# Depthwise convolution inside a GLU projection: who builds the Toeplitz weights, and where the phase products and the convolution stand

## What was changed

The Toeplitz builds move from GpSimd to VectorE, and those of the blocks in the loop are split in two pieces of two operations each. The first two blocks' builds move from the loading of the constants to the end of the passes for tiles 7 and 8. In the loop the two halves of `to_phases` stand one GLU part apart, and `conv` of a block follows the third GLU part of the next block. The halo tile's statistics, scaling and transposes are placed one by one. The evictions of the phase products and of the convolution are all on ScalarE (before, half were on VectorE). The layer norm's subtraction moves from GpSimd, where it was done for all 8 blocks at once, to VectorE beside the multiplication, and half of the evictions behind the layer norm move from VectorE to ScalarE.

```diff
--- before.py
+++ after.py
@@ -517,8 +517,6 @@
             glu_load(3)
             S.dma('pool', mb[:, :, :], masks_d, writes=['mb'])
             for i in range(2):
-                tbuild(i)
-            for i in range(2):
                 state_load(i)
             S.dma('sp', bones, bones_d, writes=['bones'])
             S.dma('sp', smask, smask_d, writes=['smask'])
@@ -588,10 +586,10 @@
             if n + 2 < 8:
                 state_load(n + 2)
 
-        def tbuild(n):
+        def tbuild(n, qs=(0, 1, 2, 3)):
             w4n = w4[:, 144 * n:144 * n + 144]
-            for q in range(4):
-                S.op('pool', lambda e: e.tensor_tensor(out=v3(tpw[n % 2][q], 36), in0=mkap(dmask[:, 0:1], [[0, 36], [1, 32]]), in1=mkap(w4n[:, 36 * q:36 * q + 1], [[1, 36], [0, 32]]), op=ALU.mult),
+            for q in qs:
+                S.op('dve', lambda e: e.tensor_tensor(out=v3(tpw[n % 2][q], 36), in0=mkap(dmask[:, 0:1], [[0, 36], [1, 32]]), in1=mkap(w4n[:, 36 * q:36 * q + 1], [[1, 36], [0, 32]]), op=ALU.mult),
                      ['dmask', 'w4'], ['tp%d_%d' % (n % 2, q)])
 
         def to_phases(n, half):
@@ -602,10 +600,7 @@
                 for f in range(4):
                     S.op('pe', lambda e: e.matmul(PS[bk][32 * f:32 * f + 32, 0:264], lhsT=identb[:, 32 * q:32 * q + 32], rhs=uph[hi][:, f, :], start=True, stop=True, skip_group_check=True),
                          ['uph%d' % hi, 'identb'], [PSK[bk]])
-                if q2 == 0:
-                    S.op('act', lambda e: e.copy(out=uP[ui][:, q, :], in_=PS[bk][:, 0:264]), [PSK[bk]], ['uP%d_%d' % (ui, q)])
-                else:
-                    S.op('dve', lambda e: e.tensor_copy(out=uP[ui][:, q, :], in_=PS[bk][:, 0:264]), [PSK[bk]], ['uP%d_%d' % (ui, q)])
+                S.op('act', lambda e: e.copy(out=uP[ui][:, q, :], in_=PS[bk][:, 0:264]), [PSK[bk]], ['uP%d_%d' % (ui, q)])
 
         def conv(n):
             ui = n % 2
@@ -622,10 +617,7 @@
                     q = 2 * hf + q2
                     b_ = vecP[:, 0, 4 * n + q:4 * n + q + 1]
                     src_ = PS[bk][:, 256 * q2:256 * q2 + 256]
-                    if q2 == 0:
-                        S.op('act', lambda e: e.activation(out=yP[:, n, q, :], in_=src_, func=AF.Identity, bias=b_), [PSK[bk], 'vecP'], [yk])
-                    else:
-                        S.op('dve', lambda e: e.tensor_scalar(out=yP[:, n, q, :], in0=src_, scalar1=b_, scalar2=None, op0=ALU.add), [PSK[bk], 'vecP'], [yk])
+                    S.op('act', lambda e: e.activation(out=yP[:, n, q, :], in_=src_, func=AF.Identity, bias=b_), [PSK[bk], 'vecP'], [yk])
                 yh = yP[:, n, 2 * hf:2 * hf + 2, :]
                 if n == 0 and hf == 0:
                     S.op('act', lambda e: e.activation(out=v3(yss, 2), in_=yh, func=AF.Square), [yk], ['yss'])
@@ -634,8 +626,6 @@
                     S.op('act', lambda e: e.activation(out=v3(sqt, 2), in_=yh, func=AF.Square), [yk], ['sqt'])
                     S.op('dve', lambda e: e.tensor_tensor(out=v3(ysum, 2), in0=yh, in1=v3(ysum, 2), op=ALU.add), [yk, 'ysum'], ['ysum'])
                     S.op('dve', lambda e: e.tensor_tensor(out=yss, in0=sqt, in1=yss, op=ALU.add), ['sqt', 'yss'], ['yss'])
-            if n + 2 < 8:
-                tbuild(n + 2)
 
         def conv_out(n):
             u_, uk = u2[n % 2], 'u2%d' % (n % 2)
@@ -675,9 +665,10 @@
                 scales[ti + 2] = tile_stats(ti + 2)
             if ti in (1, 4):
                 warm(10)
-            if ti < 9:
-                for n, part in GLU_AT.get(ti, ()):
-                    glu(n, part)
+            for n, part in GLU_AT.get(ti, ()):
+                glu(n, part)
+            if ti in (7, 8):
+                tbuild(ti - 7)
         S.alias(['uP%d_%d' % (i, f) for i in range(2) for f in range(4)], ['hb_b'])
         S.alias(['y%d' % n for n in range(4)] + ['yS'], XBK[0:4])
         glu(0, 2)
@@ -691,45 +682,65 @@
         glu_load(5)
         glu(2, 2)
         conv(0)
-        to_phases(1, 0)
-        conv_out(1)
-        to_phases(1, 1)
         glu_end(2)
         S.alias(['y%d' % n for n in range(4, 8)], XBK[0:4] + ['uph2'])
         S.dma('sp', convs_d[:, 0:26, :], state_d.rearrange("(s r) c -> s r c", r=30)[:, 4:30, :], writes=['convs'])
         ht = [NFIRST]
 
-        def halo_norm():
-            tile_norm(ht[0])
-            if ht[0] + 2 < len(tiles):
-                tile_load(ht[0] + 2)
+        hscale = []
+
+        def halo_stats():
+            if ht[0] < len(tiles):
+                hscale.append(tile_stats(ht[0]))
+
+        def halo_scale():
+            if hscale:
+                hscale.pop()()
+                if ht[0] + 2 < len(tiles):
+                    tile_load(ht[0] + 2)
 
         def halo_T():
             tile_T(ht[0])
             ht[0] += 1
-            if ht[0] < len(tiles):
-                halo_norm()
-
-        halo_norm()
+
+        halo_stats()
+        halo_scale()
         for n in range(3, 8):
+            two = n % 2 == 0
+            if n == 3:
+                to_phases(1, 0)
             glu(n, 0)
+            if n == 3:
+                conv_out(1)
+                to_phases(1, 1)
+            tbuild(n - 1, (0, 1))
+            conv_out(n - 1)
+            if two:
+                halo_T()
+                halo_stats()
             to_phases(n - 1, 0)
-            conv_out(n - 1)
-            if n % 2 == 0:
+            glu(n, 1)
+            if two:
+                halo_scale()
+            tbuild(n - 1, (2, 3))
+            if n == 3:
+                conv(1)
+            if not two:
                 halo_T()
             to_phases(n - 1, 1)
-            glu(n, 1)
-            if n % 2 == 1:
+            if not two:
+                halo_stats()
+            glu(n, 2)
+            glu_end(n)
+            if two:
                 halo_T()
-            conv(n - 1 if n > 3 else 1)
-            glu(n, 2)
-            if n == 3:
-                conv(2)
-            glu_end(n)
-            if n % 2 == 0:
-                halo_T()
+                halo_stats()
+            halo_scale()
+            conv(n - 1)
             if n == 3:
                 S.alias(['Wq', 'Wqb'], ['gluw2', 'gluw3'])
+            if n == 7:
+                tbuild(7)
             if n == 4:
                 glu_load(6)
                 qkv_load(2, 'q')
@@ -809,13 +820,10 @@
             S.op('dve', lambda e: e.scalar_tensor_tensor(out=rsd, in0=PS[4][:, 0:256], scalar=1.0 / 1024, in1=sqt[:, 0:256], op0=ALU.mult, op1=ALU.subtract), [PSK[4], 'sqt'], ['yss'])
             ln_root(rsd, 'yss')
 
-        def ln_sub(n):
+        def ln_norm(n):
             yk = 'y%d' % n
-            S.op('pool', lambda e: e.tensor_tensor(out=yP[:, n, :, :], in0=yP[:, n, :, :], in1=mkap(mu[:, 0:1], [[0, 4], [1, 256]]), op=ALU.subtract), [yk, 'ysum'], [yk])
-
-        def ln_mul(n):
-            yk = 'y%d' % n
-            S.op('dve', lambda e: e.tensor_tensor(out=yP[:, n, :, :], in0=yP[:, n, :, :], in1=mkap(rsd[:, 0:1], [[0, 4], [1, 256]]), op=ALU.mult), [yk, 'yss'], [yk])
+            for t, key, op in ((mu, 'ysum', ALU.subtract), (rsd, 'yss', ALU.mult)):
+                S.op('dve', lambda e: e.tensor_tensor(out=yP[:, n, :, :], in0=yP[:, n, :, :], in1=mkap(t[:, 0:1], [[0, 4], [1, 256]]), op=op), [yk, key], [yk])
 
         yB = ab(YR, 8192).rearrange("p (n q m) -> p n q m", n=8, q=4)
 
@@ -836,7 +844,11 @@
                     for q in range(4):
                         S.op('pe', lambda e: e.matmul(PS[bk][32 * q:32 * q + 32, 256 * f2:256 * f2 + 256], lhsT=identb[:, 32 * f:32 * f + 32], rhs=yB[:, n, q, 0:256], start=True, stop=True, skip_group_check=True),
                              ['y%d' % n, 'identb'], [PSK[bk]])
-                S.op('dve', lambda e: e.tensor_copy(out=mkap(cT[:, n, 520 * fh:520 * fh + 1], [[260, 2], [1, 256]]), in_=v3(PS[bk][:, :], 2)), [PSK[bk]], ['cT%d_%d' % (n, fh)])
+                dst = mkap(cT[:, n, 520 * fh:520 * fh + 1], [[260, 2], [1, 256]])
+                if fh == 0:
+                    S.op('act', lambda e: e.copy(out=dst, in_=v3(PS[bk][:, :], 2)), [PSK[bk]], ['cT%d_%d' % (n, fh)])
+                else:
+                    S.op('dve', lambda e: e.tensor_copy(out=dst, in_=v3(PS[bk][:, :], 2)), [PSK[bk]], ['cT%d_%d' % (n, fh)])
 
         def ln_sample():
             sq, s2, m_, r_ = sqt[:, 0:128], sqt[:, 128:160], sqt[:, 160:176], sqt[:, 176:192]
@@ -1174,7 +1186,7 @@
             i = lctr[0]
             lctr[0] += 1
             if i < 8:
-                ln_mul(i)
+                ln_norm(i)
             if 1 <= i <= 8:
                 ln_silu(i - 1)
             if 2 <= i <= 9:
@@ -1203,8 +1215,6 @@
                         ln_sample()
                     if qi == 3:
                         ln_mean()
-                        for n in range(8):
-                            ln_sub(n)
                     if qi >= 4:
                         ln_step()
                 if qi % 4 == 3:
```

## The computation

```python
def conv_branch(u, u_past, w_dw, b_dw, ln_g, ln_b, w_pw, b_pw):
    uc = jnp.concatenate([u_past, u], axis=1)
    y = lax.conv_general_dilated(uc, w_dw[:, None, :], window_strides=(1,), padding='VALID',
                                 dimension_numbers=('NWC', 'WIO', 'NWC'),
                                 feature_group_count=D_CONV) + b_dw      # width 31, 1024 channels
    y = jax.nn.silu(layer_norm(y, ln_g, ln_b))
    return y @ w_pw + b_pw, uc[:, -(CONV_WIDTH - 1):]

def decoder_layer(...):
    h = rms_norm(x, g_mix)
    z = h @ w_in                              # [glu | q | k | v | gate_conv | gate_attn]
    glu = z[..., :o1] + b_glu
    u = glu[..., :D_CONV] * jax.nn.sigmoid(glu[..., D_CONV:])
    ...                                       # q, k, v, rotary, three dilated window attentions
    conv_out, new_conv = conv_branch(u, u_past, w_dw, b_dw, ln_g, ln_b, w_pw, b_pw)
    attn_out = o_att.reshape(N, L, ATT_OUT) @ w_o_att
    x = x + (gate_conv * conv_out + gate_attn * attn_out) @ w_out
    hf = rms_norm(x, g_ffn)
    x = x + (jax.nn.silu(hf @ w_gate) * (hf @ w_up)) @ w_down
```

## Baseline

| what | value |
|---|---|
| time, median of 3 runs | 2117.54 us (2115.16 to 2216.35) |
| the profiled execution: time, span of its slowest core | 2115.18 us, 2113.6 us |
| TensorE matmuls busy | 2014.0 us (95%) |
| VectorE busy | 750.6 us (36%) |
| ScalarE busy | 446.7 us (21%) |
| GpSimd busy | 173.7 us (8%) |
| chain of waits: TensorE's share, VectorE's, ScalarE's | 91%, 3%, 2% |

### One profiled run, no edit

How to read it: one execution, slowest core, us unless ns; L and a number is a source line. 1 busy time by engine, 2 the same in 40 slices (tenths; PEclk the granted TensorE clock), 3 DMA queues, 4 the chain that set the end, 5 groups by cost and what they waited for, 6 DMA issues and landing times.

```text
span 2113.6 us, 34933 instructions; the slowest of 8 cores (2109.8 to 2113.6 us)
## 1 busy us (share of the span) xinstructions
PE 2014.0 (95%) x13541; PEld 1261.1 (60%) x13630; DVE 750.6 (36%) x1187; ACT 446.7 (21%) x826; POOL 173.7 (8%) x166
## 2 busy tenths in 40 slices
PE   6878879999999999999999999999999999999997
PEld 3545545665554566666788656556565565565653
DVE  4566564222232322222225141441423414324126
ACT  4444445332223311111004100000000000000013
POOL 0554140000000000000000000000000000000000
PEclk9988899999999999999999999999999999999999
DMA  9615234249678695983571738558476355343323
GB/s 245 119 53 123 52 81 102 74 100 157 108 135 144 108 200 92 179 156 68 96 172 22 145 61 143 99 98 149 73 137 109 62 108 95 60 88 72 67 59 143
DMA packets 48360, 230.13 MB, mean 109 GB/s; under 512 B 9693, under 2 KB 22093, under 8 KB 32813
## 3 DMA queue, kind: packets, MB, share of 16 engines
q0 software_dynamic: 28128, 137.84, 39.2%
q1 hardware_dynamic: 20070, 90.06, 15.9%
HBM read 349.99 MB, written 59.99 MB: 194 GB/s over the span
## 4 chain that ended last, share of the span: by engine, by line
PE 91%; DVE 3%; ACT 2%; issue 2%; DMA 2%; SPq 0%; DVEq 0%; ACTq 0%; POOLq 0%
PE ps L125 91%; DVE arena L125 3%; ACT arena L125 2%; DMA arena<-xext 1%; DMA arena<-wglu 1%; ACT L125 0%; DMA y<-arena 0%; SPq L142 0%; DVEq L85 0%; ACTq L85 0%; SPq L85 0%; POOLq L85 0%
## 5 line engine op out<-in xcount | busy, mean ns | idle before, releaser
L125 PE MATMUL ps<-arena 128*128 128x348 bf16 (+10 forms) x13541 | 2014.0, 316 | 85.6 <-DVE arena L125 49.4
L125 PEld LDWEIGHTS ps<-arena 128*128 128x128 bf16 (+2 forms) x13630 | 1261.1, 101 | 838.1 <-issue 129.7
L125 DVE TENSOR_TENSOR arena<-ps,arena 128x512 f32<-128x512 f32 (+5 forms) x729 | 413.2, 569 | 910.8 <-PE ps L125 716.1
L125 ACT ACTIVATE arena<-ps 128x348 f32<-128x348 f32 (+3 forms) x284 | 132.5, 476 | 1072.8 <-PE ps L125 1071.7
L125 ACT ACTIVATE arena<-arena 128x1 f32<-128x1 f32 (+8 forms) x183 | 125.1, 691 | 183.0 <-DVE arena L125 149.1
L125 DVE SCALAR_TENSOR_TENSOR arena<-ps,arena 128x348 f32<-128x348 f32 (+4 forms) x74 | 46.7, 631 | 282.6 <-PE ps L125 273.7
L125 DVE TENSOR_TENSOR arena<-arena 128x348 bf16<-128x348 f32 (+9 forms) x179 | 126.5, 713 | 33.9 <-ACT arena L125 19.3
L125 POOL TENSOR_TENSOR arena<-arena 128x1152 bf16<-128x1152 bf16 (+1 forms) x40 | 102.9, 2603 | 98.9 <-PE ps L125 78.8
L125 ACT COPY arena<-ps 128x512 bf16<-128x512 bf16 (+7 forms) x141 | 82.7, 601 | 114.9 <-PE ps L125 113.2
L125 DVE SCALAR_TENSOR_TENSOR arena<-arena 128x2048 bf16<-128x2048 f32 (+5 forms) x36 | 83.3, 2314 | 37.8 <-ACT arena L125 34.9
L125 ACT CAST arena<-ps 128x384 bf16<-128x384 f32 (+1 forms) x88 | 43.0, 489 | 185.1 <-PE ps L125 183.0
(11 more groups left out here) (19 smaller groups left out, 51.2 us busy)
## 6 DMA issues: line engine op xcount, KB each, us to landing
arena<-wgu POOLq DMA_DIRECT2D x44, 1024.0 KB, 9.0
arena<-wgate POOLq DMA_DIRECT2D x16, 1408.0 KB, 17.7
arena<-w_down POOLq DMA_DIRECT2D x11, 2048.0 KB, 28.4
arena<-xext SPq DMA_DIRECT2D x19, 1024.0 KB
arena<-wqkv POOLq DMA_DIRECT2D x8, 2048.0 KB, 20.2
kso<-ck SPq DMA_DIRECT2D x16, 1022.0 KB
vso<-cv SPq DMA_DIRECT2D x16, 1022.0 KB
arena<-wglu POOLq DMA_DIRECT2D x8, 1024.0 KB, 13.7
```

What stands on the lines that cost most here:

```text
L125: self.q[eng].append(lambda e, meth=meth, a=a, kw=kw, s=s: getattr(e, meth)(*a, **kw).then_inc(s, 1))
```

## On the chip

Change in run time: -0.95%.

The changed kernel is faster by 1%: the ratio of its times to those of the kernel before is 0.9905 (95% interval 0.9889 to 0.9921), 2095.5 us against 2116.5 us. The forecast was 2086 us, within 2064 to 2108 us.

The account below looks back on a forecast made before the run. The prediction took TensorE to bound the kernel: 35 us less between 82 and 350 us, about 4 us more ahead of it, 31 us less in sum, so 2086 us, 8 times in 10 between 2064 and 2108.

Parts of the forecast that it names:

- Most of the 29.4 us of waiting before the phase products: In the loop, before the 128x264 products: the largest part of TensorE's idle time, 29.4 us, shrinks with a GLU part between pairs.
- 25 us of waiting go and 20 stay, the clock rises to 0.92, and the stretch takes 35 us less: Between 82 and 350 us: of 45.2 us idle some 25 go; at clock 0.92 it takes 233 us, 35 less.
- About 4 us are lost ahead of the loop: At the start-up: the first two builds on VectorE between tile evictions delay the sample tile's transposes, about 4 us more.
- A build costs 1.6 us on VectorE and the additions give back 24 us: On VectorE: builds take 1.6 us each, 51 us in all; 30 additions, faster with GpSimd idle, give back about 24.
- The layer norm's wait for GpSimd goes: In the layer norm: two VectorE operations of about 1.4 us replace a 2024 ns multiplication and a wait for GpSimd.
- The slower side: In eight blocks: VectorE releases late, each waits some 6 us, clock stays 0.88, time 2135 us; no chance of its own.

## Afterwards

### Why the prediction was right, and what was off in it

The main cause of the 1% is shown: in the loop where the convolution is threaded through the GLU projections and in the layer norm behind it, the same work takes 221.7 instead of 250.7 us, 15.7 us of it less waiting by TensorE and 13.2 us shorter matmuls at a granted clock of 0.96 instead of 0.88. TensorE's waits for VectorE fell from 25.1 to 7.8 us, while those for ScalarE rose from 18.0 to 20.8 us. What the prediction did not see is that no part of the change brings this alone. Each of three parts, taken back by itself, costs more than half of the gain (the two columns on the right are medians of the eight cores):

| taken back from the changed kernel | whole kernel, ratio to before | loop and layer norm, us | TensorE idle in it, us |
|---|---|---|---|
| nothing | 0.9905 | 221.5 | 29.4 |
| the places in the loop (old order of products, convolution, builds and halo tiles; new engines) | 0.9985 | 234.0 | 34.8 |
| all builds on GpSimd, behind the convolution | 0.9981 | 245.1 | 44.9 |
| phase and convolution evictions half on VectorE | 0.9976 | 234.7 | 37.8 |
| the layer norm's subtraction on GpSimd | 0.993 (two runs) | 226.5 | 31.9 |
| the first two blocks' builds on GpSimd | 0.9881 | 222.0 | 29.7 |
| everything (the kernel before) | 1 | 249.7 | 43.8 |

The first three cost 17 us (12 by the faster half of the runs), 16 us and 15 us. That is over 40 us together, where the whole change brings 20. TensorE waits for the last of several things that stand in order on VectorE and ScalarE: an eviction behind a tile's scaling, a square behind the sample tokens' product, a bank behind both. Where one of them stays late, part of the wait moves and does not go: with the builds behind the convolution on GpSimd only 14.2 us of waiting stand before the phase products, but TensorE is idle for 44.9 us, as long as before. The clock stays at 0.90 to 0.94 in these three runs (0.86 and 0.88 on two cores). That most of the gain needs all three together follows from the runs that take one back; a run with the new places alone was not made.

Point by point, each first as the prediction has it:

- **Most of the 29.4 us of waiting before the phase products goes, since a GLU part stands between two uses of the same banks.** Right: 8.3 us are left, and with the old order alone put back there are 25.4 to 26.9 us again on six of eight cores (16.1 and 16.2 us on two cores with a lower clock). But the GLU part is not enough by itself: with it in place and half of the evictions on VectorE, 20.3 us of waiting were left.
- **25 us of waiting go and 20 stay, the clock rises to 0.92, and the stretch takes 35 us less.** This term was sized wrong. On equal work 15.7 us of waiting went and 28.8 stayed. In each of the four middle blocks of the loop TensorE still waits once for ScalarE, 2.7 to 3.5 us, by turns before a halo tile's transposes and before phase products. ScalarE itself is late there because of VectorE: the eviction of the convolution's second half waits until VectorE has added up the first half (2.62 us in the first such block), since the program treats both halves as one buffer, and that addition stands behind a halo tile's scaling of 2.35 us. What it would give to treat the halves as two buffers was not tested. The clock rose to 0.96 and gave 13.2 us where the prediction had 10, a good third of what was missing. Together the stretch takes 29.0 us less instead of 35.
- **About 4 us are lost ahead of the loop.** Sized too small: 7.3 us. Two trains of four builds, 5.2 us each, stood ahead of a tile's eviction and scaling on VectorE, and TensorE waited 6.17 and 5.80 us for them. With these eight builds on GpSimd the waits were 2.39 and 0.75 us and the kernel took 2090.9 us, 5 us less than the changed one.
- **A build costs 1.6 us on VectorE and the additions give back 24 us.** Right, and cheaper still: 1.35 us a build, and 24.5 us back (44.7 to 20.2 us). VectorE was busy for less than before.
- **The layer norm's wait for GpSimd goes.** The gain is right: with the subtraction back on GpSimd the kernel took 5 us more. But VectorE had not stood idle for GpSimd (0.0 us before its multiplications in the kernel before). Its own operations took longer beside the subtractions: a rotary addition that TensorE waits for up to 2.37 us instead of 0.29, the multiplication 3.38 us instead of 1.22.
- **The slower side: VectorE becomes the late releaser and the time is 2135 us.** This happened only at the start-up. In the loop, builds in pieces of two (2.62 us) held up nothing that showed; the last block's four in one train stood ahead of a rotary operation, and TensorE waited 1.75 us there.

In sum the prediction had 31 us, 35 in the stretch less 4 ahead of it; measured were 21.7 us, 29.0 less 7.3. Both terms were off to the same side, so that the forecast came out 9.5 us too low.

Of the lead of 21.7 us at the end of that stretch 19.7 us reach the end of the span; where the other 2 us go was not tested.

### What to carry to other kernels

A wait of TensorE that several in-order queues feed gives little back until all of them are early: look, for each matmul that waits, at what stands ahead of its eviction on its engine, and count the gain only when the last of these has moved. Moving work off GpSimd paid twice here, since VectorE's own operations became shorter too (additions of 690 instead of 1513 ns). But put such work on VectorE behind what TensorE waits for next, not ahead of it, and in short pieces: trains of four builds held TensorE up by some 4 and 5 us at the start-up, pieces of two by nothing that showed. Compare two traces between the same events, not in the same window: idle time and clock then fall apart into terms that add up. And look at all cores: a core with a lower clock can show less waiting, since its matmuls take longer (with the old order put back, 16.2 us before the phase products on a core at 0.86, 25.9 us on one at 0.92 in the same execution), and read by itself it would mislead.

### What the runs showed of the hardware

An operation on VectorE can stand still for as long as a whole train of GpSimd operations. With builds on GpSimd that began just before it, a scaling of 32 elements, 0.24 us elsewhere, took 15.46 us, until the last of eight builds (16.62 us) had ended. All eight cores show it (15.45 to 15.46 us), and two blocks earlier in the same kernel 7.70 us behind a train of four. In other places the two slowed each other instead: the additions of 512 elements took 1513 ns in the mean of the kernel before, where many ran beside GpSimd's builds, and 690 ns where none did; a build took 2591 ns in the mean there, and 2.08 us (16.62/8) where VectorE stood still. The Trainium skill, page "SBUF — State Buffer", section "Who interferes with whom", says that GpSimd shares VectorE's second pair of ports, and that of a VectorE instruction in a two-port mode and a GpSimd instruction the one issued first holds the pair for the whole instruction while the other is blocked and not throttled. The trace agrees that the scaling waits and is not merely slowed; but here it waited for eight instructions of 2.08 us, not for one. What decides between the two cases was not tested.

TensorE's clock rose with less waiting: from 0.88 to 0.96 of full speed (2.4 GHz) in the same work when its idle time fell from 44.5 to 28.8 us, so that nearly half of the gain (13.2 of 29.0 us) came as shorter matmuls. But the idle time alone does not set it: with all builds on GpSimd behind the convolution TensorE was idle for 44.9 us, as long as before, at a clock of 0.92, and with the old order put back one core had 26.7 us of idle time at a clock of 0.86 and another, in the same execution, 35.0 us at 0.92.
